# First layer of a four-layer kernel: silu of the gate tiles as a tanh on ScalarE and one VectorE operation

## What was changed

Silu leaves the first layer's z tiles. ScalarE writes tanh(z/2) into the tile's home and signals a new semaphore `z_tanh`; VectorE waits for it and writes (tanh + 1) * z over it, z still read from bank 7, and signals `z_taken`, which TensorE (for the bank) and GpSimd (for the tile) wait for as before. ScalarE's part stands where the Silu stood. VectorE's part stands behind score(i) of the same step i = 8t - 3, ahead of any z_low_half of that step; for tile 0 it stands ahead of the low parts of the transposed compressed maps. The factor 0.5 goes into the copy of the gates. Two unused semaphores of the last flow are no longer made. Nothing else moves.

```
-            nc.scalar.activation(z_home(t), bank(Z_BANK), ACT.Silu).then_inc(z_taken, 1)
+            nc.scalar.activation(z_home(t), bank(Z_BANK), ACT.Tanh, scale=0.5).then_inc(z_tanh, 1)
+
+        def z_take(dve, t):
+
+            dve.wait_ge(z_tanh, t + 1)
+            nc.vector.scalar_tensor_tensor(out=z_home(t), in0=z_home(t), scalar=1.0, in1=bank(Z_BANK),
+                                           op0=ALU.add, op1=ALU.mult).then_inc(z_taken, 1)
...
                 if f is nsa_flow:
+                    for t in range(1, KC):
+                        if i == z_step(t) + 2:
+                            z_take(dve, t)
                     for t in range(2, KC):
                         if i - z_split_step(t) - 2 in (0, 1):
                             z_low_half(dve, t, i - z_split_step(t) - 2)
...
                         if i == z_step(t) + 2:
-                            z_take(act, t)
+                            z_half_tanh(act, t)
...
-            nc.scalar.activation(gate[:], bank(3, NT * GATES), ACT.Copy).then_inc(bank_free["act"], 1)
+            nc.scalar.activation(gate[:], bank(3, NT * GATES), ACT.Copy, scale=0.5).then_inc(bank_free["act"], 1)
...
-            z_take(act, 0)
+            z_half_tanh(act, 0)
...
             project_vector(dve, "nsa_k", low_keys)
+            z_take(dve, 0)
             for g in range(3):
                 compress_turned_low(dve, g)
```

More of the change, by code:

```diff
@@ L199, in _program @@
         z_loaded, z_high, z_ready = [sem("z_loaded0"), sem("z_loaded1")], sem("z_high"), sem("z_ready")
-        z_done, z_taken = sem("z_done"), sem("z_taken")
+        z_done, z_tanh, z_taken = sem("z_done"), sem("z_tanh"), sem("z_taken")
         cmp1_low = sem("cmp1_low")
@@ L250, in __init__ @@
                 self.pv = sem(f"{name}_pv")
-                self.strip = [sem(f"{name}_strip0"), sem(f"{name}_strip1")]
+                self.strip = [sem(f"{name}_strip{p}") for p in range(0 if name == "mla" else 2)]
             def group(self, g):
@@ L1480, in out_low_part, with z_half_tanh @@
                 low.then_inc(w_ready, NSA_OUT - Z_UNIT + 1 if n == NSA_OUT else 1)
-        def z_take(act, t):
+        def z_half_tanh(act, t):
             act.wait_ge(z_done, t + 1)
```

## The program it belongs to

```
gate = jax.nn.sigmoid(gate.astype(jnp.float32)).reshape(b, s, G, J, 3)
...
o = gate[..., 0:1] * o_c + gate[..., 1:2] * o_s + gate[..., 2:3] * o_w
o = o.astype(u.dtype).reshape(b, s, NSA_WIDTH) * jax.nn.silu(z)
return o @ w_out
```

## The kernel as it stood

| | us |
|---|---|
| median of 3 executions | 1412.5 |
| lowest, highest | 1408.88, 1413.79 |
| the profiled execution's own time | 1407.71 |
| its span on the core | 1405.6 |
| TensorE busy in the span | 1340.8 (95%) |
| ScalarE busy | 738.8 (53%) |
| VectorE busy | 670.9 (48%) |
| GpSimd busy | 752.4 (54%) |

### One profiled run, no edit

One profiled execution on the slowest core, in us unless ns is written; L12 is line 12 of the kernel. 1 busy time (PEld: TensorE's weight loads), 2 busy tenths in 40 slices (PEclk: granted clock), 3 DMA queues, 4 the chain that ended last, 5 costly groups with the idle time before them and its releaser, 6 DMA issues.

```text
span 1405.6 us, 20957 instructions
## 1 busy us (share of the span) xinstructions
PE 1340.8 (95%) x7738; PEld 1096.0 (78%) x7738; DVE 670.9 (48%) x1637; ACT 738.8 (53%) x1562; POOL 752.4 (54%) x788
## 2 busy tenths in 40 slices
PE   6999989998899999999999999999999999999997
PEld 5878767776788787887788888778889887778885
DVE  4343467677451444554330011891463436887135
ACT  4253378787442366666442323893544355887252
POOL 4443146567545456665554435587545524586652
PEclk9999999999999999999999999999999999999999
DMA  6242011101324322221443223334216322002322
GB/s 234 90 151 90 15 46 46 46 31 61 135 106 150 122 89 76 90 76 61 150 180 120 90 94 116 125 117 165 105 62 228 108 89 73 2 16 100 141 90 60
DMA packets 28901, 138.66 MB, mean 99 GB/s; under 512 B 3584, under 2 KB 4096, under 8 KB 18048
## 3 DMA queue, kind: packets, MB, share of 16 engines
q1 hardware_dynamic: 15200, 98.05, 19.9%
q10 hardware_dynamic: 13600, 39.27, 8.0%
HBM read 127.86 MB, written 8.39 MB: 97 GB/s over the span
## 4 chain that ended last, share of the span: by engine, by line
PE 78%; DVE 8%; ACT 6%; POOL 4%; issue 2%; DMA 1%; SPq 0%; POOLq 0%; ACTq 0%; DVEq 0%
PE psum L524 48%; PE psum L558 9%; PE psum L1501 3%; PE psum L1529 3%; PE psum L1430 3%; PE psum L1549 3%; DVE w_free L1611 2%; PE psum L1078 2%; PE psum L1052 2%; POOL w_lo L479 1%; PE psum L774 1%; POOL w_free L1744 1%; PE psum L1514 1%; ACT w_free L964 1%; DVE arena L918 1%
## 5 line engine op out<-in xcount | busy, mean ns | idle before, releaser
L479 POOL TENSOR_TENSOR w_lo<-w_raw,w_hi 128x512 fp32r<-128x512 f32 (+2 forms) x147 | 378.1, 2587 | 276.9 <-ACT w_hi L468 267.6
L468 ACT ACTIVATE w_hi<-w_raw 128x2048 fp32r<-128x2048 f32 (+2 forms) x84 | 154.2, 1835 | 89.9 <-DMA w_raw<-in_weights 76.0
L524 PE MATMUL psum<-w_hi,split 128*128 128x512 f32 x608 | 195.3, 394 | 2.8 <-POOL w_lo L479 2.2
L524 PE MATMUL psum<-u_lo,w_hi 128*128 128x512 f32 (+1 forms) x428 | 169.1, 395 | 1.6 <-POOL w_lo L479 1.6
L524 PE MATMUL psum<-u_hi,w_hi 128*128 128x512 f32 (+1 forms) x428 | 166.8, 390 | 0.0
L524 PE MATMUL psum<-u_hi,w_lo 128*128 128x512 f32 (+1 forms) x428 | 166.8, 390 | 0.0
L964 ACT ACTIVATE w_free<-w_free,neg_max 128x512 f32<-128x512 f32 (+3 forms) x256 | 148.4, 585 | 11.9 <-DVE neg_max L1611 10.7
L524 PE MATMUL psum<-w_hi,u_lo 128*128 128x512 f32 (+2 forms) x352 | 134.4, 382 | 1.8 <-DVE u_lo L924 1.8
L1744 POOL TENSOR_SCALAR w_free<-w_free,inv,gate 128x256 f32<-128x256 f32 (+3 forms) x128 | 82.5, 654 | 99.6 <-DVE inv L1617 99.1
L524 PEld LDWEIGHTS psum<-w_hi,split 128*128 128x128 f32 x608 | 114.3, 188 | 27.4 <-POOL w_lo L479 3.1
L524 PE MATMUL psum<-w_hi,u_hi 128*128 128x512 f32 (+2 forms) x352 | 132.8, 377 | 0.0
(11 more groups left out here) (244 smaller groups left out, 2797.7 us busy)
## 6 DMA issues: line engine op xcount, KB each, us to landing
w_raw<-in_weights SPq DMA_DIRECT2D x83, 1024.0 KB, 4.8
x<-x_scratch ACTq DMA_DIRECT2D x12, 512.0 KB, 5.2
w_raw<-in_weights SPq DMA_DIRECT2D x10, 512.0 KB, 3.8
gain<-in_gains ACTq DMA_DIRECT2D x9, 512.0 KB, 5.2
gain<-in_strips ACTq DMA_DIRECT2D x16, 256.0 KB, 2.8
spare<-in_strips ACTq DMA_DIRECT2D x16, 256.0 KB, 2.8
x_scratch<-x ACTq DMA_DIRECT2D x8, 512.0 KB, 4.0
gain<-in_near ACTq DMA_DIRECT2D x8, 512.0 KB, 4.5
```

The source lines that it names most:

```text
L468: high = nc.scalar.activation(w_hi[b][:, c], w_raw[b][:, c], ACT.Copy)
L479: low = nc.gpsimd.tensor_tensor(w_lo[b][:, c], w_raw[b][:, c], w_hi[b][:, c].bitcast(F32), ALU.subtract)
L524: mm = nc.tensor.matmul(dst, lhs, rhs, start=(a == 0 and k == 0 and (wl, ul) == (0, 1)), stop=(a + 1 == u and k + 1 == nk and (wl, ul) == ...
```

## On the chip

The kernel now needs 0.52% less time.

The changed kernel takes 1404.28 us (median of 6, 1403.67 to 1405.05) against 1412.41 us (median of 6, 1408.88 to 1413.79): ratio 0.9948, 95% interval 0.9935 to 0.996. A second timing of the same two kernels gave 0.9958 (0.9945 to 0.997), 1403.0 against 1408.87 us. So the medians are 8.1 and 5.9 us apart (7.3 and 5.9 by the ratios), where 4.7 was forecast. The changed kernel is faster by 0.4 to 0.5%, and both intervals leave out no change.

A forecast was written before the change was run, and what follows sets the result against it. TensorE, busy 95% of the span, was taken as the bound, so only its waits count. The terms 0.4 + 0.6 - 3.1 - 2.6 = -4.7 us took the median 1412.5 to 1407.8 us, range 1403.5 to 1412.8.

The forecast's parts named there:

- Tiles 2 to 6: First layer's middle tiles: add_out's wait goes, the wait ahead of z_fill grows; 0.61 us won per tile, 3.1 over five.
- rival (a): The table loads stay because tanh isn't in Exp's table; time 1413.5 us, no change; 5%.
- Tile 7: Last z tile: z_take lies in VectorE's idle time, the whole pair of loads is won, 2.6 us.
- Rival (e): Tile 7's gain isn't passed on because GpSimd doesn't get ahead; -2.1 us are left, 1410.4 us; 8%.
- Tile 0: First z tile: TensorE's next z chunk waits for VectorE's new operation; 0.4 us lost.
- Tile 1: Second z tile: z_take stands ahead of the z_low_half that TensorE waits for; 0.6 us lost.
- Rival (c): Longer waits ahead of each z_fill lower TensorE's clock at six tiles; +5.5 us, time 1418; 3%.
- forecast case: The prediction's main case for the whole kernel's time: 1406.5 to 1409.5 us, held at 65%.
- rival (d): More gain: one or two clock drops, behind tile 1 or at the pipeline's thin end, go; 1404 to 1406 us; 12%.

The follow-up runs named there:

- e9: The kernel before, unchanged, profiled once more for the spread of its executions: single execution 1411.97 us.
- e3: The changed kernel with Silu in the place of tanh, so table loads and VectorE's operation both there: 1411.46 us, ratio 1.0025 to the kernel before.
- e2: The kernel before with a Copy (scale 0.5) for the Silu, no table loads, nothing added on VectorE: 1395.16 us, ratio 0.9914.
- e4: The changed kernel with z_take of tiles 2 to 7 ahead of the score on VectorE: 1398.72 us, ratio 0.9934 to the kernel before.
- e6: The changed kernel with all takes of tiles 1 to 7 and tile 1's z_low_half ahead of the score: 1395.1 us, ratio 0.9906 to before.
- e5: The changed kernel, unchanged, profiled again; its second timing gave 1403.0 us, ratio 0.9958 to the kernel before.
- e7: The changed kernel with z_take of tile 1 behind the z_low_half of the same step: 1402.84 us, ratio 0.9957 to the kernel before.
- e10: The changed kernel, unchanged, profiled once more: single execution 1405.53 us.
- e1: The kernel before, unchanged, run again for the spread of its executions: 1409.35 us against 1407.54, ratio 1.0005.
- e8: The kernel before, unchanged, profiled once more for its lost clock: single execution 1411.02 us.

## Looking back

### Why the prediction came out as it did

**Tiles 2 to 6** came out as worked out. The wait forecast at 0.9 is 0.94; VectorE's operation, taken as 0.69 from L661, is 0.68 (rows of this shape at 0.68 were in the trace, against the prediction's "below 0.69 no row"; it changes nothing); the stretch of 3.37 us is 3.39. The tile distance is 23.45 instead of 24.12: 0.67 each, 0.61 forecast.

**The loads go.** None of the 16 loads of the earlier trace rows is left, so rival (a) is out. The Trainium skill ("ScalarE: Activation LUTs", Table sets: the hidden batching unit) puts tanh in exp's set, and the trace agrees. The Trainium skill ("ScalarE: Activation LUTs", What ACT_TABLE_LOAD costs) adds a drain of about 1.38 us to each load. It doesn't show in the earlier trace rows, where the 1.91 us from one load's start to the next are the load and the Silu, nor in the gain of tile 7, which was 2.75 us for the pair of loads, 2.57.

**Tile 7.** Values to values, from tile 6 to tile 7, it is 24.10 us before and 21.35 after, 2.75 less; 2.6 was forecast. The timeline, for the earlier trace rows:

```profile
324.40 0.68 DVE L1492 SCALAR_TENSOR_TENSOR gain<-gain,psum 128x512 f32<-128x512 f32 x1
325.00 0.48 DVE L1629 TENSOR_TENSOR w_lo<-psum,x_r 128x128 fp32r<-128x128 f32 x2
...
325.63 0.66 PE L1535 MATMUL psum<-ident,w_free 128*128 128x128 f32 x4
326.52 0.35 PE L1555 MATMUL psum<-w_hi,split 128*128 128x256 f32 x1 [0.23 <-DVE arena L1637]
```

The 2.15 us wait has gone and 0.23 of the 0.73 is left. Nothing holds the rest of the pipeline back: its last transposes start at 355.26 instead of 359.61, and the second layer at 456.26 instead of 460.64, so nothing of the 4.2 to 4.4 us is lost again. Rival (e) is out.

**Tile 0** cost 0.4 us as forecast: TensorE's work ahead of it lay 0.42 us earlier in this profile, and the z chunk started at the same time, 165.96, behind a wait for L1492.

**Tile 1** is the term of the sum that was mis-sized: 0.6 us lost by forecast, 1.8 measured. The wait grew from 1.49 to 2.09 us, as worked out, but the granted clock then stood at its lower level for twice as long. The timeline and the stretch of 7 us behind it, for the earlier trace rows:

```profile
180.47 0.68 DVE L1492 SCALAR_TENSOR_TENSOR arena<-arena,psum 128x512 f32<-128x512 f32 x1
...
181.07 0.68 DVE L1462 TENSOR_TENSOR w_lo<-w_raw,w_hi 128x512 fp32r<-128x512 f32 x1
...
181.80 0.79 PE L1430 MATMUL psum<-u_lo,w_hi 128*128 128x512 f32 x1 [2.09 <-DVE w_lo L1462]
```

```profile
181.00:188.00 7.00, 6.20 (x23) 4.41 (x23) 2.26 (x9) 1.06 (x5) 1.30 (x2) 0.51 0.01 2
```

7 x 0.49 = 3.4 us instead of 1.7; TensorE's next transposes behind a wait start 1.8 us late (194.59 instead of 192.79), 0.6 from the wait and 1.2 from the clock. Rival (c) named the mechanism and put it at the wrong place: the tiles in the middle never showed it, in any profile. One argument against (c) rested on a single execution: that the clock stayed at 1.00 behind the 2.15 us of tile 7. In three of the four profiles of before it fell there.

**The sum.** Corrected by the 1.2 us at tile 1, the steps give 0.4 + 1.8 - 3.4 - 2.7 = -3.9, and the pair of profiles shows -4.35 at 355 us, 0.42 of it chance ahead of tile 0. That pair is 3.8 us apart as a whole, where 4.7 was forecast for it.

The medians are 5.9 to 8.1 us apart, and that the forecast's range holds them is in part luck. The measured 1404.28 us lies outside the forecast case (1406.5 to 1409.5) and inside rival (d)'s 1404 to 1406, near the low end of the range. The prediction took the gain of one profile off the median of many, and that profile was the one with the least lost clock. The three others of before lose another 5.1, 6.8 and 10.3 us of clock, and their time in the layer grows by 2.4 to 5.9 us. Of this loss 1.7, 3.4 and 3.4 us lie behind the waits of tile 7. There, in e9, the transposes took 1.09 us, in the profile of before 0.63:

```profile
329.77 1.09 PE L1529 MATMUL psum<-ident,w_free 128*128 128x128 f32 x4 [2.15 <-DVE w_lo L1623]
```

This drop stands in three of the five profiles that have the waits of tile 7 (e3 is the fifth, and has none) and in none of the seven without the loads. That the removed wait is what removes it is the likeliest reading; no run isolates tile 7 by itself. The rest of the loss lies elsewhere: the two later drops cost 3.4 us each instead of 1.7, and in e9 another 3.4 us stood at tile 1. Drops of 3.4 us at the later places stand also in e2, e4 and e6, which have no loads, so the change isn't shown to prevent them, and why the changed kernel's three profiles have none stays open. So the time of rival (d) came, as a mean over executions and worth about 3 us (304.3 against 301.4), but not as it was written: the two drops of the thin end that it counted are still there in the changed kernel, 1.7 us each. Moving the takes of tile 1 shows the link of wait and clock at its own place: 2.09 us of wait and a drop, 0.88 and none.

### What to carry to other kernels

Work out a handed-over operation by where it stands in its new engine's queue: 0.68 us of VectorE cost 1.17 us a tile behind the score and nothing in the tile distance ahead of it. Table loads of 20.5 us were worth 12, because only waits of the bound engine count; find them tile by tile, and treat first and last tiles by themselves. One profile of a kernel with thin places is one draw: profile it a few times and compare the granted clock of the thin stretch before a difference of a few us is explained.

### What the runs showed of the hardware

At tile 1, behind two earlier waits of TensorE of 1.25 and 0.92 to 0.99 us, a wait of 2.09 to 2.21 us came with 3.4 us of lost clock in all six profiles that have it (after, e3, e4, e5, e7, e10). Behind or around 1.49 us the loss was 0 (e1 and the Copy), 1.7 (the profile of before, e8) or 3.4 (e9), and around 0.88 us, seen once, 0. In e1, e3 and e9 another 1.7 us were lost just behind the first of these waits. Every drop between 155 and 375 us, in all twelve profiles, cost 1.7 or 3.4 us. The same program lost between 5.1 and 15.4 us of clock in one layer over four executions, and its time there grew by less than that, from 301.4 to 307.3 us; that TensorE waits for others in the thin stretch anyway would explain the difference, but no run shows it by itself. A tanh of 128x512 out of PSUM took 0.60 to 0.61 us with a scale of 0.5, a Silu without one 0.60. VectorE's (tanh + 1) * z of that shape, with one operand in PSUM, took 0.68 to 0.69.
